# The seventh block product of each second-matrix tile taken in digits like the other six

### Which function is being tuned?

```python
# first block, both layers
h = rmsnorm(x, norm_mlp[i])
x = x + jnp.square(jax.nn.relu(h @ w_ff1[i])) @ w_ff2[i]

# second block, both layers
def sq_relu_mlp(x, w1, w2):
    return jnp.square(jax.nn.relu(x @ w1)) @ w2
x = layer_norm(ALPHA * x + sq_relu_mlp(x, mlp_w1[i], mlp_w2[i]), ln_ffn_g[i], ln_ffn_b[i])
```

### What was edited?

`t_sums[2]` gets a high digit (`t_hi[2]`, one more rounding on ScalarE, ahead of the next emptying of bank 0) and a low digit (`t_lows[pre][2]`, one more subtraction on VectorE), and the hidden block gets its low digit by a further small subtraction on VectorE (`dve_hidden_last`, ahead of the tile's block sums). The two float32 matmuls per tile become two `products`, six matmuls. The digits of the hidden sums keep their width of 1024. One clearing by GpSimd after the last MLP of the first block waits for TensorE's last read of the second-to-last tile.

```diff
-DIGIT_SUMS = 2
+DIGIT_SUMS = 3
 DIGIT_FORMS = 2 + DIGIT_SUMS
...
-    S_WIDTH = 256 * DIGIT_FORMS
+    S_WIDTH = 4 * 256
...
+                pe.wait_ge(form_lo.sem, st.at(form_lo, DIGIT_FORMS * m + 4))
+                by_digits(bank[2], 3, t_hi[1], t_lows[pre][1], final, form_used)
+                pe.wait_ge(last_low.sem, st.at(last_low, m + 1))
+                pe.wait_ge(form_lo.sem, st.at(form_lo, DIGIT_FORMS * m + 5))
                 for u in range(2):
-                    mm(bank[6], hid_f[:, s + 2 * u + 1, P:S], t_sums[pre][2][:, u, :], first and u == 0, False)
+                    f = s + 2 * u + 1
+                    products(bank[6], hid_hi[:, f, P:S], hid_lo[:, f, P:S], t_hi[2][:, u, :], t_lows[pre][2][:, u, :],
+                             first and u == 0, False, None)
...
-        if DIGIT_SUMS > 1:
-            act.wait_ge(t_summed.sem, st.at(t_summed, 4 * m + 3))
-            act.activation(t_hi[1], t_sums[pre][1], ACT.Copy).then_inc(st.up(form_hi), 1)
+        for i in range(1, DIGIT_SUMS):
+            act.wait_ge(t_summed.sem, st.at(t_summed, 4 * m + 2 + i))
+            act.activation(t_hi[i], t_sums[pre][i], ACT.Copy).then_inc(st.up(form_hi), 1)
...
-        forms += [(2 * i + 2, t_lows[pre][i], t_sums[pre][i], t_hi[i]) for i in range(DIGIT_SUMS)]
+        forms += [((2, 4, 5)[i], t_lows[pre][i], t_sums[pre][i], t_hi[i]) for i in range(DIGIT_SUMS)]
...
+    def dve_hidden_last(st, dve, pre, n):
+
+        s = 4 * (n % 2)
+        hi, lo, h = (v[:, s:s + 4, :].rearrange("p (u v) t -> p u v t", v=2)[:, :, 1, P:S] for v in (hid_hi, hid_lo, hid_f))
+        dve.wait_ge(hid_hi_ready.sem, st.at(hid_hi_ready, FB // 2 * mlp_nth(pre) + 2 * n + 2))
+        dve.tensor_tensor(lo, h, hi.bitcast(F32), ALU.subtract).then_inc(st.up(last_low), 1)
...
             dve_hidden_sums_low(st, dve, pre, n)
+            dve_hidden_last(st, dve, pre, n)
             dve_form_sums(st, dve, tiles, pre, n)
...
         pool.wait_ge(form_used.sem, DEPTH * form_used.per_layer)
-        for v in (b4, magtab[:, :, 0:1]):
-            pool.memset(v, 0.0).then_inc(st.up(zeroed), 1)
+        pool.memset(b4, 0.0).then_inc(st.up(zeroed), 1)
+        pool.wait_ge(tile_used.sem, Where(DEPTH - 1).value(tile_used, TILES.index(f"ff2.{LAST - 1}") + 1 + RING))
+        pool.memset(magtab[:, :, 0:1], 0.0).then_inc(st.up(zeroed), 1)
```

More of the change, by code:

```diff
@@ L477, in program @@
     s_summed, s_high, s_low = sig("s_summed", LAST), sig("s_high", LAST), sig("s_low", LAST)
+    last_low = sig("last_low", LAST)
     form_used, seven_read, y_copied = sig("form_used", 4 * LAST), sig("seven_read", 1), sig("y_copied", 1)
@@ L787, in seven_rest @@
                             mm(o, hid_hi[:, s + 2 * u + v, 0:P], w[:, u, v, 0:BANK], False, final and u == 1 and v == 0)
-                sh, sl, sums_ = s_hi[n % 2], s_lo[n % 2], s_sum[n % 2]
+                sh, sl = s_hi[n % 2], s_lo[n % 2]
                 def by_digits(o, form, hi, low, stop, signal):
@@ L1435, in dve_mlp_seven @@
         dve_hidden_sums_low(st, dve, pre, 0)
+        dve_hidden_last(st, dve, pre, 0)
         dve_form_lows(st, dve, tiles, pre, 0, range(3, DIGIT_FORMS))
```

### Where does the old version spend its time?

How to read it: one execution, slowest core, us unless ns; L and a number is a source line. 1 busy time by engine, 2 the same in 40 slices (tenths; PEclk the granted TensorE clock), 3 DMA queues, 4 the chain that set the end, 5 groups by cost and what they waited for, 6 DMA issues and landing times.

```text
span 1445.8 us, 20133 instructions
## 1 busy us (share of the span) xinstructions
PE 1414.5 (98%) x8416; PEld 1188.4 (82%) x8416; DVE 1092.6 (76%) x1326; ACT 815.7 (56%) x998; POOL 289.4 (20%) x109
## 2 busy tenths in 40 slices
PE   7999999999999999999999999999999999999997
PEld 5788888888877788888889788688888888888886
DVE  5337667989952365859999769878998857689988
ACT  4565636666445553646657356656666326277662
POOL 4598150000028695410000000000000005000000
PEclk9999999999999999999999999999999999999999
DMA  8833336555546642445756443305565453155551
GB/s 306 302 122 122 139 128 222 204 202 193 189 144 236 214 148 91 156 168 199 234 179 200 167 162 110 137 28 206 204 219 189 151 203 117 46 207 210 207 194 68
DMA packets 121227, 250.28 MB, mean 173 GB/s; under 512 B 15041, under 2 KB 27057, under 8 KB 121009
## 3 DMA queue, kind: packets, MB, share of 16 engines
q1 hardware_dynamic: 120872, 248.90, 48.9%
q10 hardware_dynamic: 264, 0.10, 0.0%
HBM read 247.94 MB, written 1.05 MB: 172 GB/s over the span
## 4 chain that ended last, share of the span: by engine, by line
PE 80%; DVE 11%; ACT 5%; issue 1%; POOL 1%; DMA 1%; DVEq 0%; ACTq 0%
PE psum L522 77%; PE psum L529 4%; DVE w_lo L1283 2%; POOL w_lo L1283 1%; DVE w_lo L1290 1%; DVE w_lo L1393 1%; DVE big L1381 1%; DVE x L1462 1%; ACT w_hi_big L1319 1%; DMA ring<-in_mlp_w 1%; DVE ring L1381 1%; ACT s_hi L1327 1%; DVE big L2962 1%; ACT w_hi_tmp L1253 1%; ACT w_hi_tmp L1263 0%
## 5 line engine op out<-in xcount | busy, mean ns | idle before, releaser
L522 PE MATMUL psum<-ht_hi,w_lo 128*128 128x256 f32 x960 | 279.7, 292 | 5.5 <-ACT work L1337 4.1
L522 PE MATMUL psum<-w_lo,ht_hi 128*128 128x512 f32 (+1 forms) x576 | 222.2, 389 | 0.8 <-DVE w_lo L1283 0.8
L522 PEld LDWEIGHTS psum<-ht_hi,w_lo 128*128 128x128 f32 x960 | 180.0, 187 | 15.5 <-issue 14.4
L522 PEld LDWEIGHTS psum<-w_lo,ht_hi 128*128 128x128 f32 x576 | 108.4, 188 | 22.1 <-DVE w_lo L1283 1.3
L522 PE MATMUL psum<-ht_lo,w_hi_tmp 128*128 128x256 f32 x448 | 125.1, 279 | 0.0
L522 PE MATMUL psum<-ht_lo,w_hi_rows 128*128 128x256 f32 x448 | 125.0, 279 | 0.0
L522 PE MATMUL psum<-ht_hi,w_hi_tmp 128*128 128x256 f32 x448 | 124.8, 279 | 0.0
L522 PE MATMUL psum<-ht_hi,w_hi_rows 128*128 128x256 f32 x448 | 124.8, 279 | 0.0
L1283 POOL TENSOR_TENSOR w_lo<-ring,w_hi_work 128x2048 fp32r<-128x2048 f32 x12 | 57.5, 4789 | 250.3 <-ACT w_hi_work L1263 250.3
L1310 ACT ACTIVATE w_hi_work<-ring 128x2048 fp32r<-128x2048 f32 x28 | 53.6, 1915 | 74.1 <-DMA ring<-in_w_ff 39.1
L522 PEld LDWEIGHTS psum<-ht_lo,w_hi_tmp 128*128 128x128 f32 x448 | 85.2, 190 | 5.8 <-issue 5.7
(11 more groups left out here) (443 smaller groups left out, 3935.4 us busy)
## 6 DMA issues: line engine op xcount, KB each, us to landing
ring<-in_w_ff SPq DMA_DIRECT2D x32, 2048.0 KB, 8.0
ring<-in_mlp_w SPq DMA_DIRECT2D x32, 2048.0 KB, 8.4
ring<-in_w_in SPq DMA_DIRECT2D x19, 2048.0 KB, 7.8
ring<-in_w_out SPq DMA_DIRECT2D x4, 2048.0 KB, 7.7
ring<-in_w_ple_gate SPq DMA_DIRECT2D x4, 2048.0 KB, 7.8
ring<-in_sb_ssm_w_in SPq DMA_DIRECT2D x4, 2048.0 KB, 8.1
ring<-in_dsa_w_in SPq DMA_DIRECT2D x3, 2048.0 KB, 8.0
ring<-in_w_up_nsa SPq DMA_DIRECT2D x2, 2048.0 KB, 8.1
```

The source lines that it names most:

```text
L522: ins = pe.matmul(o, lhsT, rhs, start=start, stop=stop)
```

### How fast was the old version?

| what | number |
|---|---|
| median of the runs | 1449.52 us |
| span of the profiled execution | 1445.8 us |
| TensorE busy (PE) | 1414.5 us, 98% |
| VectorE busy (DVE) | 1092.6 us, 76% |
| ScalarE busy (ACT) | 815.7 us, 56% |
| GpSimd busy (POOL) | 289.4 us, 20% |
| granted TensorE clock | 1.00 in the MLP stretches asked for |
| all waits of PE for ScalarE's line 1337 (bank 0 emptied) | 6.6 us, 7 times |
| stretch 321 to 343 us, one MLP step: PE, DVE, ACT busy | 22.00, 19.61, 13.94 us |
| one rounding `t_hi<-big`, 128x1024, on ScalarE (28 of them) | 1.04 us |
| one sum of hidden blocks, 128x256, on VectorE (line 1401) | 0.43 us |

### What was predicted before the run?

TensorE was taken to bound the MLP steps. Four MLPs at 2.5 + 1.5 us lost, less about 1 us at the ends, made some 14 us slower: 1462 us, range 1447 to 1474.

### Did it help?

Change in run time: +0.54%.

The changed kernel takes 1457.70 us, the median of 20 runs (1453.49 to 1471.33), against 1448.89 us for the kernel before beside it. The ratio is 1.0054, with a 95% interval from 1.0035 to 1.0074: slower by about half a per cent. The ratio is taken over the fast runs, which leaves out one of the kernel before that took 2843.08 us; the quotient of the two medians is 1.0061. The profiled execution of the changed kernel is one of its longer ones (1459.48 us, a span of 1457.5 us).

A forecast was written before the change was run, and what follows sets the result against it.

The forecast's parts named there:

- the added rounding on ScalarE: Ahead of the emptying of bank 0: one more rounding of 1.04 us, moving the emptying back by about 0.9 us.
- the five steady steps of each MLP: Steps behind each MLP's first: the delayed loop through bank 0 costs about 2.5 us more over the five.
- the first steps: First steps of the MLPs, where bank 0 is already waited for: should lose another 1.5 us in each MLP.
- TensorE's gain: Six digit matmuls take 1.40 us against 1.72 for the float32 pair: 0.32 us less in 28 tiles, 9 us.
- The loop: From one emptying of bank 0 to the next: 22.2 us with slow loads, 21.4 with earlier ones, against 21.35 before.
- the time of the load: Within the loop through bank 0: next tile landed 9.3 us after 312.36, or a microsecond sooner in some steps.
- no slack was left ahead of bank 0: Emptying runs right behind the roundings, 327.21 to 327.79, and TensorE resumes at about 327.9, so it moves back about 0.9 us.
- VectorE: Each MLP step: about 1.5 us more work against 1.29 us idle; 19.9 us become some 21.4, above TensorE's new 21.0.

### Why was the prediction right, and where its parts were wrong?

The forecast was about 14 us slower, 1462 us, and the kernel is 8.8 us slower, 1457.70 us. The direction was right, and so was the operation that costs, the added rounding on ScalarE. Where it costs was not: of the forecast, 10 us lay in the five steady steps of each MLP and 6 us in the first steps (those up to the end of `ff1.2`, where TensorE already waited before the change); in the profiled execution it was 0.4 and 12.0 us. That the total came as near as it did is in part luck.

- **The main cause.** One rounding of 1.04 us on ScalarE stands ahead of the emptying of bank 0 (ScalarE's copy of the results of half a tile `ff1.n` out of it), for which TensorE already waited 1.0 us at the first step of each MLP. With that rounding alone added to the kernel before, it took 1461.54 us against 1448.69: 12.9 us more, the loss of the whole change and more. With the rounding only moved behind the emptying, the changed kernel took 1450.75 us, against 1457.70 with it ahead. In the profiled executions this gave back 4.3 us in the first steps and 6.2 us in the further ones, where the rounding in its first place had used up what TensorE gained. With VectorE's added subtractions alone the kernel took 2.2 us more, and with TensorE's new matmuls alone 5.7 us less: 12.9, 2.2 and -5.7 us are 9.4, near the 8.8 of the whole change.
- **TensorE's gain** of 0.32 us per tile was right (1.72 to 1.40 us). The new matmuls alone gave 5.7 us of the 9 that 28 tiles would be, in the steps where TensorE sets the pace; these went from 21.42 to 21.13 us, not from 21.35 to 21.0 as forecast. In the first steps the gain is lost in the wait for bank 0.
- **The first steps** were forecast to lose 1.5 us each. In the profiled execution they lost 3.0 us on average, of which 1.45 us is the clock (5.8 us over the four); the rest, 1.55 us, is what was forecast. The step that failed priced the longer wait and not what follows it: the idle time of TensorE grew from 1.0 to 2.75 us, and behind it the granted clock was at 1.2 GHz for a time in three of four MLPs, where the same 48 matmuls took 7.3, 7.3 and 8.5 us and not 5.7. With TensorE kept at work through that wait by 11 useless matmuls, the kernel took 1452.06 us, 5.6 us less than without them.
- **The five steps behind the first** were forecast to lose 2.5 us per MLP. They lost 0.1 us per MLP (429.0 against 428.6 us for all twenty). The loop was right in kind: bank 0 emptied, half of `ff1`, its buffer free, the next tile landed, sums and roundings, bank 0 again. With the third rounding in it, a step that TensorE does not set is the time from the emptying to the next tile's first rounding plus 13.1 us (8.22 gave 21.35, 8.40 gave 21.50, 9.41 gave 22.51); without it the constant is 12.2 (9.35 gave 21.53). What was wrong is the time from the emptying to the first rounding, which is the time of the load. It was read as 9.3 us from one step of the first MLP, and the forecast reckoned with a mixture of that and a microsecond less; the mean of twenty steps of the kernel before is 8.4 us, and of the changed kernel 8.3. So the loop came to about 21.4 us, which swallows TensorE's gain (21.13 us) and costs no more. The statement that no slack was left ahead of bank 0 held for that one step: 12.2 us behind a load of 8.4 us is 20.6 us, 0.8 us less than TensorE's 21.42.
- **VectorE** was forecast to need 21.4 us per step and so to rise above TensorE. With the rounding moved, VectorE's step with both subtractions took 21.10 us and TensorE's 21.13: the forecast's sum is 0.3 us too high, 0.2 us of it a short wait of VectorE behind one of its subtractions that was counted as work. With the subtractions alone the kernel took 2.2 us more. Of this 1.9 us lie in the four first steps, where bank 0 is emptied later because a subtraction stands ahead of the block sums.

The forecast of the first steps was too low and that of the further steps too high, so they offset each other in part. The forecast's own sum is also a little off: 4 times 4.0 us less about 1 us is 15 us, not 14. In the runs the clock also shows as spread: the changed kernel's runs range over 7.4 us without the longest (1471.33), and go with the mean granted clock, 1453.9 us on average at 0.996 (two runs), 1456.1 at 0.995 (six), 1457.6 at 0.994 (five), 1459.0 at 0.993 (five) and 1460.9 at 0.992 (one). That mean is of the whole execution: outside the MLPs the clock falls in every profiled execution, in the kernel before too (0.71 from 925 to 930 us). Why some loads land at 8.0 us and others at 9.4 was not tried and stays open.

### What carries over to other kernels?

An operation added to an engine that is busy for half the time costs what it delays, and its place in that engine's order decides this: ask what stands right behind it and who waits for that. Where TensorE already waits, price a longer wait twice, once for the time and once for the pace of the matmuls behind it; reading the granted clock of the stretch behind each such wait shows whether the second price is paid. Take the time of a load in a loop from all its turns, not from one.

### What did the runs show of the hardware?

The granted clock fell behind idle times of TensorE shorter than 3 us, and not every time. At this one place it fell in three of four MLPs behind 2.75 us of idle time (the changed kernel), in three of four behind 1.98 us (the rounding alone) and in three of four behind 1.8 us (the rounding moved); behind 1.5, 1.36 and 1.0 us it fell in none of four each. In all these cases TensorE had been busy for at least 9.99 of the 10 us before the wait. A fall cost 1.5 us on most occasions, behind 1.8 to 2.75 us of idle time, and 2.7 us on one, as much as the idle time itself. Where the wait was filled with matmuls, down to 0.2 or 0.3 us of idle time, it fell in none of eight. What decides between a fall and none behind the same idle time is not shown.

Behind the fall, matmuls of 256 columns started 0.22 us apart, and 0.11 to 0.12 us apart once it was over; no pace between was read, and the means of 0.64 to 0.77 are stretches with both. The Trainium skill, "TensorE: Matmul & The Clock Gate", section "What's actually happening", says that the gate was measured at two settings only, for 1.2 and 2.4 GHz, and that how many matmuls run at the lower one at the start of a kernel differs between runs of it. The trace agrees on the settings, with its two paces. On the second point it shows the like within one execution and in the midst of the kernel: 5.7, 7.3 or 8.5 us for the same work behind the same wait.
